# A transformer kernel of several blocks: pieces of 3, 3, 4 for ten-tile layers, another order at the mixer's joints, and six head pairs normed earlier

## The diff under test

It does four things. Ten-tile layers are cut into pieces of 3, 3 and 4 tiles. In the mixer, the root and the normalisation of heads 0 and 1 come after the last group's exponents and weights, the second output piece's high part is cut there too, and heads 2 and 3 are both turned after the third strip. Behind the mixer's output, each tile's sum of squares comes before the adding of the tile ahead of it, and the squares of x come later on ScalarE, in the first feed-forward too. In the recurrence, the buffers of the core lie in the memory of the operands, the variances are summed in two banks (pairs 0 to 5, pairs 6 and 7), pairs 0 to 5 are normed, gated and cut in the last stretch, and the first piece of `rwkv_wo` is cut there; pairs 6 and 7 follow inside the projection.

```diff
 def last_splits(kt_all):
-    return splits(kt_all, kt_all % 4 or 4)
+    return splits(kt_all) if kt_all % 4 == 0 else [(0, 3), (3, 3), (6, 4)]
...
     for t in range(NB):                       # out_tokens_vector
         gain(1, t)
+        if tag == "mix":
+            sum_squares(t)
         if t:
             add_x(t - 1)
-        sum_squares(t)
-        gain_kept(1, t)
+        if tag != "mix":
+            sum_squares(t)
+            gain_kept(1, t)
...
         if cg:                                # out_tokens_scalar
+            if t == 2 and tag != "2":
+                square_x_scalar(k, tag, 0)
             act.wait_ge(*s.post_rstd.at((tag, "sum", t)))
...
-            if t and tag != "2":
-                square_x_scalar(k, tag, t - 1)
...
-    square_x_scalar(k, tag, NB - 1)           # turn_back_scalar
+    for t in range(1, NB):
+        square_x_scalar(k, tag, t)
...
-def core_memory(k, ctx):
+def core_memory(k):
...
+    k.GM = [[masked(hh), masked(hl)], [masked(wh[1]), masked(wl[1])]]
+    k.BK = [hh[:, n * T:(n + 2) * T].rearrange("p (x c t) -> p x c t", x=2, c=NB) for n in (3, 6)]
+    k.XT = [heads(hl[:, n * T:(n + 2) * T]) for n in (3, 6)]
...
+EARLY = 6
+NORMS = 2 * EARLY + 3
...
+        if j == KT:                           # core_order
+            parts.append((norms(), NORMS))
...
+    def norms():                              # core_tensor
+        k.bank.give(("var", 0))
+        yield
+        yield
+        for j in range(EARLY):
+            norm_tile_tensor(k, j)
+            yield
+            yield
...
+def norm_tile_tensor(k, j):
+    b, n = j // EARLY, j % EARLY
+    out = take(k, ("rs", j), k.s.mixed, ("rs", j))
+    k.pe.wait_ge(*k.s.prep.at(("rs", b)))
+    k.pe.matmul(out[:, :], k.c("head_row", 16)[:, n * P:n * P + P], (k.RN, k.RN2)[b][:, :], start=True,
+                stop=True).then_inc(*k.s.prep_mm.tick(("rs", j)))
+
+def norm_tile_vector(k, j):
+    dve, s, o = k.dve, k.s, k.scratch[j % 6][:, :]
+    dve.wait_ge(*s.prep_mm.at(("rs", j)))
+    dve.scalar_tensor_tensor(out=o, in0=k.R[:, j, :], scalar=k.vec("rwkv_lnx_w", j), in1=k.bank["rs", j][:, :],
+                             op0=ALU.mult, op1=ALU.mult).then_inc(*s.mixed.tick(("rs", j)))
+    yield
...
+    dve.tensor_tensor(by_chunk(o), by_chunk(o), k.V[:, :, j * P:(j + 1) * P], ALU.mult).then_inc(*s.mixed.tick(("gated", j)))
+    if j % EARLY:
+        lower_tile_vector(k, j - 1)
+    yield
...
+    def norms():                              # core_vector
+        for half in range(2):
+            w = slice(half * T // 2, (half + 1) * T // 2)
+            dve.wait_ge(*s.rw_root.at(("var", 0)))
+            dve.reciprocal(k.RN[:, w], k.RN[:, w]).then_inc(*s.prep.tick(*([("rs", 0)] if half else [])))
+            yield
+        for j in range(EARLY):
+            yield from norm_tile_vector(k, j)
+        lower_tile_vector(k, EARLY - 1)
+        yield
...
+    def norms():                              # core_scalar
+        root_scalar_of_heads(k, 0)
+        yield
+        cut_hi(k, k.place["act"] + 1)
+        yield
+        for j in range(EARLY):
+            yield
+            upper_tile_scalar(k, j)
+            yield
...
+    cut_lo(k, k.place["pool"] + 1)            # core_gpsimd, at its end
...
+    def last_tiles(n):                        # rwkv_out_tensor: after the third strip
+        if n == 2:
+            for j in range(EARLY, KT):
+                norm_tile_tensor(k, j)
...
-        if n in (2, 3):                       # mixer_tensor
-            head_turned_tensor(k, n)
+        if n == 2:
+            head_turned_tensor(k, 2)
+            head_turned_tensor(k, 3)
...
         if g == 6:                            # mlstm_scalar
             load_post_gain(k, "mix", "norm_mix_post_2")
+        if g == NG - 1:
             root(0)
+            cut_hi(k, k.place["act"] + 1)
...
+        if g == NG:                           # mlstm_vector
+            normalise(0)
         if g >= 2:
             divide(g - 2)
-        if g == 7:
-            normalise(0)
```

More of the change, by code:

```diff
@@ L2098, in rwkv_gpsimd @@
             pool.memset(k.LT[1], 0.0).then_inc(*s.cleared.tick(("lt", 1)))
-def core_memory(k, ctx):
[L2105 to L2121, removed]
+def core_memory(k):
+    k.op_ctx.close()
+    with ExitStack() as ctx:
+        hh, hl = (k.sb(f"rw_over_{n}", [P, KT * T], F32, ctx)[:, :] for n in ("h_hi", "h_lo"))
+        wh, wl = ([k.sb(f"rw_over_{n}_{i}", [P, PIECE], F32, ctx)[:, :] for i in range(2)] for n in ("w_hi", "w_lo"))
+    k.open_operands()
+    if [p[0] for p in k.pieces].index("rwkv_wo") % 2:
+        wh, wl = wh[::-1], wl[::-1]
+    masked = lambda ap: ap[:, 0:3 * T].rearrange("p (n c t) -> p n c t", n=3, c=NB)
+    heads = lambda ap: ap.rearrange("p (c u t) -> p c u t", c=NB, u=2)
+    k.GM = [[masked(hh), masked(hl)], [masked(wh[1]), masked(wl[1])]]
+    k.BK = [hh[:, n * T:(n + 2) * T].rearrange("p (x c t) -> p x c t", x=2, c=NB) for n in (3, 6)]
+    k.XT = [heads(hl[:, n * T:(n + 2) * T]) for n in (3, 6)]
+    k.XC = [k.diag, by_chunk(hh[:, 5 * T:6 * T])]
+    k.XO = heads(hl[:, 5 * T:6 * T])
+    k.IX.append(heads(wh[0][:, 0:2 * T]))
+    k.MX = by_chunk(wh[0][:, 2 * T:2 * T + NB * HD])
+    k.W2.append(wh[0][:, 2 * T + NB * HD:2 * T + NB * HD + D - 2 * P])
+    k.AT.append(wl[0][:, 0:T])
+    k.SQ = wh[1][:, 3 * T:4 * T]
+    small = [wl[1][:, 3 * T + n * P:3 * T + (n + 1) * P] for n in range(4)]
+    k.ST, k.RH, k.SA = small[0:2], small[2], small[3]
+    k.RN2 = k.TWA[0:16, :]
 def mask(k, name):
@@ L2161, with core_order @@
 HEAD, FIRST, INVERT, STATES, REST, GATES = 15, 2, 3 * (LEVELS - SEED) + 2, 3 * NB + 2, 7, 2 * (KT - 1)
-def core_order(k, head, first, invert, states, rest, gates):
+EARLY = 6
+NORMS = 2 * EARLY + 3
+def core_order(k, head, first, invert, states, rest, gates, norms):
     for j in range(KT + 1):
@@ L2416, in core_tensor @@
     pe, s, c = k.pe, k.s, k.c
-    var = take(k, "var", s.rw_root, "var", keep=True)
+    var = {0: take(k, ("var", 0), s.rw_root, ("var", 0), keep=True)}
     def rest(j):
@@ L2520, in states @@
         pe.wait_ge(*s.state_act.at(("square", j)))
-        pe.matmul(var[0:16, :], c("head_col")[:, 16 - 2 * j:32 - 2 * j], k.SQ[:, :], start=(j == 0),
-                  stop=(j == KT - 1)).then_inc(*s.varied.tick(j))
+        b, n = j // EARLY, j % EARLY
+        if b not in var:
+            var[b] = take(k, ("var", b), s.rw_root, ("var", b), keep=True)
+        pe.matmul(var[b][0:16, :], c("head_col")[:, 16 - 2 * n:32 - 2 * n], k.SQ[:, :], start=(n == 0),
+                  stop=j in (EARLY - 1, KT - 1)).then_inc(*s.varied.tick(j))
     def gates():
@@ L2528, in gates @@
             yield
-    core_order(k, head_tensor, first_tensor, invert, states, rest, gates)
-    gate_tile_tensor(k, KT - 1)
-    k.bank.give("var")
+    def norms():
[6 more added lines that the diff above has]
+            yield
+    core_order(k, head_tensor, first_tensor, invert, states, rest, gates, norms)
+    gate_tile_tensor(k, KT - 1)
+    k.bank.give(("var", 1))
+def norm_tile_tensor(k, j):
+    b, n = j // EARLY, j % EARLY
+    out = take(k, ("rs", j), k.s.mixed, ("rs", j))
+    k.pe.wait_ge(*k.s.prep.at(("rs", b)))
+    k.pe.matmul(out[:, :], k.c("head_row", 16)[:, n * P:n * P + P], (k.RN, k.RN2)[b][:, :], start=True,
+                stop=True).then_inc(*k.s.prep_mm.tick(("rs", j)))
@@ new lines, in norm_tile_vector @@
+def norm_tile_vector(k, j):
[4 more added lines that the diff above has]
+    yield
+    dve.wait_ge(*s.mixed.at(("rs", j)))
+    dve.wait_ge(*s.prep.at(("bv", j)))
+    dve.scalar_tensor_tensor(out=o, in0=o, scalar=k.vec("rwkv_lnx_b", j), in1=k.K[:, j, :], op0=ALU.add,
+                             op1=ALU.add).then_inc(*s.mixed.tick(("bonus", j)))
+    dve.wait_ge(*s.mixed.at(("bonus", j)))
+    dve.wait_ge(*s.gate.at(j))
+    dve.tensor_tensor(by_chunk(o), by_chunk(o), k.V[:, :, j * P:(j + 1) * P], ALU.mult).then_inc(*s.mixed.tick(("gated", j)))
+    if j % EARLY:
+        lower_tile_vector(k, j - 1)
+    yield
@@ new lines, in lower_tile_vector, with upper_tile_scalar, root_scalar_of_heads @@
+def lower_tile_vector(k, j):
+    k.dve.wait_ge(*k.s.h_hi.at(("rwkv_wo", j)))
+    k.dve.tensor_tensor(k.Hl[:, j, :], k.scratch[j % 6][:, :], k.Hh[:, j, :], ALU.subtract).then_inc(*k.s.h_lo.tick(("rwkv_wo", j)))
+def upper_tile_scalar(k, j):
+    k.act.wait_ge(*k.s.mixed.at(("gated", j)))
+    k.act.activation(k.Hh[:, j, :], k.scratch[j % 6][:, :], ACT.Copy).then_inc(*k.s.h_hi.tick(("rwkv_wo", j)))
+def root_scalar_of_heads(k, b):
+    act, s = k.act, k.s
+    act.wait_ge(*s.varied.at((EARLY - 1, KT - 1)[b]))
+    act.activation((k.RN, k.RN2)[b][:, :], k.bank["var", b][0:16, :], ACT.Sqrt, bias=k.c("eps")[0:16, 1:2],
+                   scale=1.0 / HD).then_inc(*s.rw_root.tick(("var", b)))
@@ L2609, in gates @@
             yield
-    core_order(k, head_vector, first_vector, invert, states, rest, gates)
-    dve.wait_ge(*s.rw_root.at("var"))
```

(37 more changed lines are left out.)

## The computation

```python
# first block, layer 1: the recurrence, its norm over each head of 64, gate, output projection
_, y = lax.scan(step, state0, ...)                       # 16 heads of 64
mean = jnp.mean(y, axis=-1, keepdims=True)
var = jnp.mean(jnp.square(y - mean), axis=-1, keepdims=True)
y = (y - mean) * lax.rsqrt(var + LNX_EPS) * lnx_w + lnx_b
out = (y + bonus).reshape(B, L, D) * g
return out @ w_o

# second block
h = swiglu(rmsnorm(x, norm_ffn1_pre), w_ffn1_in, w_ffn1_out)     # inner width 2816 = 22 tiles of 128
x = x + 0.5 * rmsnorm(h, norm_ffn1_post)
h = mixer(rmsnorm(x, norm_mix_pre), ...)   # conv half and mLSTM half (4 heads, 2 directions), @ w_out
x = x + rmsnorm(h, norm_mix_post)
h = swiglu(rmsnorm(x, norm_ffn2_pre), w_ffn2_in, w_ffn2_out)
x = x + 0.5 * rmsnorm(h, norm_ffn2_post)
```

## Baseline

| | before |
|---|---|
| median of 3 runs | 2590.8 us (2585.74 to 2594.95) |
| the profiled execution | 2595.03 us, span 2593.7 us |
| mean granted TensorE clock | 0.971 |
| TensorE matmul (PE) | 2432.4 us, 94% |
| weight load (PEld) | 1907.8 us, 74% |
| VectorE (DVE) | 979.0 us, 38% |
| ScalarE (ACT) | 853.4 us, 33% |
| GpSimd (POOL) | 1041.3 us, 40% |
| chain that ended last | PE 81%, DVE 9%, ACT 4%, issue 3%, POOL 2% |

### Its profile

One profiled execution on the slowest core, in us unless ns is written; L12 is line 12 of the kernel. 1 busy time (PEld: TensorE's weight loads), 2 busy tenths in 40 slices (PEclk: granted clock), 3 DMA queues, 4 the chain that ended last, 5 costly groups with the idle time before them and its releaser, 6 DMA issues.

```text
span 2593.7 us, 29954 instructions
## 1 busy us (share of the span) xinstructions
PE 2432.4 (94%) x12020; PEld 1907.8 (74%) x12020; DVE 979.0 (38%) x1649; ACT 853.4 (33%) x1299; POOL 1041.3 (40%) x576
## 2 busy tenths in 40 slices
PE   7988999999898899989999999999989987899998
PEld 5755788887556666657888877888778756788886
DVE  3674430221776666353202132212233553321222
ACT  3345441332333333233313333222233262422222
POOL 5577344343235333123444433444434412244433
PEclk8999999999899899989999999999999988999999
DMA  4210222322311322022223222233223201233321
GB/s 154 66 33 17 82 98 98 98 98 92 136 65 40 96 50 52 15 98 85 95 98 97 97 85 86 98 98 98 87 83 98 82 25 56 82 98 98 98 81 65
DMA packets 168082, 212.37 MB, mean 82 GB/s; under 512 B 30661, under 2 KB 97818, under 8 KB 167610
## 3 DMA queue, kind: packets, MB, share of 16 engines
q1 hardware_dynamic: 166096, 205.91, 25.2%
q10 hardware_dynamic: 1850, 4.55, 0.6%
HBM read 201.26 MB, written 9.97 MB: 81 GB/s over the span
## 4 chain that ended last, share of the span: by engine, by line
PE 81%; DVE 9%; ACT 4%; issue 3%; POOL 2%; DMA 0%; ACTq 0%; DVEq 0%; SPq 0%; POOLq 0%
PE bank L540 23%; PE bank L542 23%; PE bank L541 23%; PE bank L2334 1%; DVE score L938 1%; POOL prob L1060 1%; DVE top L935 1%; PE bank L2463 1%; POOL w_lo L523 1%; PE bank L3043 1%; DVE h_lo L664 1%; DVE ssq L696 1%; ACT w_hi L492 1%; DVE scratch L1836 1%; DVE x_t L1511 1%
## 5 line engine op out<-in xcount | busy, mean ns | idle before, releaser
L523 POOL TENSOR_TENSOR w_lo<-raw,w_hi 128x2048 fp32r<-128x2048 f32 (+2 forms) x174 | 790.2, 4543 | 1278.1 <-ACT w_hi L492 1278.1
L540 PE MATMUL bank<-h_hi,w_lo 128*128 128x512 f32 x1768 | 706.7, 400 | 31.7 <-DVE h_lo L664 15.5
L542 PE MATMUL bank<-h_hi,w_hi 128*128 128x512 f32 x1768 | 694.4, 393 | 0.0
L541 PE MATMUL bank<-h_lo,w_hi 128*128 128x512 f32 x1768 | 694.2, 393 | 0.0
L492 ACT ACTIVATE w_hi<-raw 128x2048 fp32r<-128x2048 f32 (+2 forms) x174 | 327.2, 1882 | 770.8 <-PE bank L542 770.8
L540 PEld LDWEIGHTS bank<-h_hi,w_lo 128*128 128x128 f32 x1768 | 335.6, 190 | 130.5 <-issue 32.2
L541 PEld LDWEIGHTS bank<-h_lo,w_hi 128*128 128x128 f32 x1768 | 335.9, 190 | 72.0 <-issue 3.6
L542 PEld LDWEIGHTS bank<-h_hi,w_hi 128*128 128x128 f32 x1768 | 335.2, 190 | 71.0
L540 PE MATMUL bank<-u_hi,w_lo 128*128 128x512 f32 x512 | 199.2, 389 | 0.0
L541 PE MATMUL bank<-u_lo,w_hi 128*128 128x512 f32 x512 | 199.2, 389 | 0.0
L542 PE MATMUL bank<-u_hi,w_hi 128*128 128x512 f32 x512 | 199.2, 389 | 0.0
(11 more groups left out here) (457 smaller groups left out, 3019.1 us busy)
## 6 DMA issues: line engine op xcount, KB each, us to landing
raw<-in_w_ffn_in SPq DMA_DIRECT2D x88, 512.0 KB, 4.8
raw<-in_mlp_w_up SPq DMA_DIRECT2D x32, 1024.0 KB, 5.3
raw<-in_mlp_w_down SPq DMA_DIRECT2D x32, 1024.0 KB, 5.0
raw<-in_w_ffn_out SPq DMA_DIRECT2D x20, 1024.0 KB, 5.0
raw<-in_rwkv_w_rkv SPq DMA_DIRECT2D x12, 1024.0 KB, 5.0
raw<-in_w_mix_in SPq DMA_DIRECT2D x12, 1024.0 KB, 5.1
raw<-in_dsa_w_in SPq DMA_DIRECT2D x8, 1024.0 KB, 5.3
raw<-in_dsa_w_o SPq DMA_DIRECT2D x8, 512.0 KB, 6.2
```

Source lines behind the costliest of these rows:

```text
L523: pool.tensor_tensor(k.Wl[w][:, 0:n], raw[:, 0:n], k.Wh[w][:, 0:n], ALU.subtract).then_inc(*s.w_lo.tick(i))
L540: pe.matmul(out, wl, xh, start=first, stop=False)
L541: pe.matmul(out, wh, xl, start=False, stop=False)
L542: return pe.matmul(out, wh, xh, start=False, stop=last)
```

## Expected

With TensorE busy for 94% of the span, time could come only from its waits and slow-clocked stretches. 9 + 16.7 + 13.7 = 39 us, less a tenth for new waits, 35 us: 2555 us, range 2543 to 2571 us.

## On the chip

Change in run time: -0.45%.

The changed kernel took 2578.08 us (median of 5 runs, 2577.91 to 2579.97) against 2590.8 us before: a ratio of 0.9955, 95% interval 0.9941 to 0.997. It is faster by 0.45%, some 12.7 us where 35 us were forecast.

The account below looks back on a forecast made before the run.

Parts of the forecast that it names:

- 9 us at the recurrence's end: Recurrence into projection: 19 us before dense matmuls, less 10 us for stretch growth and last pairs; about 9 us gained.
- 16.7 us in the mixer: Mixer: shorter waits before the second output piece, for weights and before turning back, plus 2 us of clock; 16.7 us.
- 13.7 us in the ten-tile layers: Ten-tile layers: three-tile pieces remove 10.7 us of waits for cut weights, and 3 us of slow clock.
- I let that stretch grow by 7 us: Recurrence's last stretch, 31 us: six pairs' norms and the first weight piece's cut lengthen it by 7 us.
- The rest of the step: Projection after the recurrence: it pays 3 us for the last two pairs.
- Queueing between the states' links: Recurrence: norm steps and cut delay states' copies, 4 to 5 us per pair; with GpSimd stalls 2600 us; slower: chance 0.02.
- The wait of 7.9 us before the second output piece: Mixer: the wait is for a late cut that now comes earlier; 7.5 us gained, and 2 us of slow clock.
- that before turning back: Behind the mixer: the 9.4 us wait loses the squares of earlier tiles and becomes some 4.7 us.
- the longest wait for weights: Mixer: 8.7 us holding a root with two table loads and a normalisation, which move behind; 2.5 us counted.
- the earlier cut on GpSimd would stall VectorE: Mixer: a possible stall, for which only 2.5 us was counted from the longest wait for weights.
- 10.7 were foreseen: Ten-tile layers: waits for cut weights, 5.5 us on ScalarE and 5.2 us on GpSimd, all go; 10.7 us.
- 3 us of clock: Ten-tile layers: slow-clocked time gained besides the waits for cut weights; 3 us.

Follow-up runs that it names:

- The kernel with early roots: The changed kernel, but root and reciprocal of the first six pairs are done one stretch earlier; 2572.5 us.
- the one with early roots and 128 rows: The changed kernel with root and reciprocal one stretch earlier and the six norm matmuls over 128 rows, 112 of zeros; 2548.4 us.

## Afterwards

### Why the prediction was wrong

The prediction summed three gains, 9 us at the recurrence's end, 16.7 us in the mixer and 13.7 us in the ten-tile layers, took a tenth off, and came to 2555 us. The kernel took 2578.1 us, 7 us above the range. One of the three had the wrong sign.

- **The step that failed: "I let that stretch grow by 7 us".** The norms of six head pairs were moved into the recurrence's last stretch, and I priced each matmul they bring at 1.1 us, at full clock, beside work that would keep its pace. That price came from another matmul, with as many columns but over 128 rows. From the first gate tile to the last pair's mean the stretch grew from 26.8 to 59.3 us, as TensorE's granted clock was 0.50 (1.2 GHz) in it instead of 1.00 (2.4 GHz). A norm took 2.0 to 2.1 us, a gate matmul that was there before 2.08 us instead of 1.12, and the state matmuls slowed too, so the expected gain of 9 us became a loss of 12.7 us by the two traces. With the mixer and ten-tile part alone the kernel took 2564.4 us, so the recurrence's part cost about 14 us by the medians. The trace of the kernel before had the price: there the norm matmuls of eight pairs took 13.45 us behind a wait of 1.43 us, 1.7 us each, at a granted clock of 0.51 although TensorE was busy for 10 us of 10. The rest of the step held: from the last pair's mean to the first dense matmul of the projection 8.2 us passed instead of 26.3.
- **The main cause: the norm matmuls contract over 16 of TensorE's 128 rows.** With the changed kernel left as it was but for these six matmuls, which then ran over 128 rows, 112 of them with zero weights, the time fell from 2578.1 to 2550.2 us, the stretch from 59.3 to 34.9 us, a growth of 8.1 us where 7 were forecast, and the clock was back at 1.00 some 3 us after its fall. The dense matmuls of the projection then began 12.4 us sooner after the first gate tile than in the kernel before. So the step was right about the work and wrong about the clock.
- **The rival, the wait.** At the head of the stretch TensorE waits 1.2 us for a root and a reciprocal. With that wait put there by itself the clock fell for 16 us, and the stretch took 35.7 us (one run). Taken away with the 16-row matmuls kept, it gave only 5.6 us (2572.5 us), and the clock fell all the same as the first of them came. It can start the fall; it doesn't explain the 60 us.
- **Queueing between the states' links**, the way to a slower kernel that the prediction named, is small. The stretch did grow by 5.4 us a pair, near the 4 to 5 us named for that way, but by the clock: with all steps in place and the clock at 1.00 for all of the stretch, or all but 3 us, it grew by 5 to 8 us for six pairs. With the norm matmuls left out, a VectorE step held up by GpSimd's cut did reach TensorE, as a wait of 1.90 us, and the clock fell behind it for some 30 us (2554.4 us). So the low clock can come without the 16-row matmuls too.
- **The clock and busy time.** TensorE was busy for 56.9 of the 60 us at 0.50, and for 27 of 31 us in the same stretch before, at 1.00. The Trainium skill, in "TensorE: Matmul & The Clock Gate", section "The HAM clock gate", says that a monitor sets the clock by how busy TensorE has been of late. Taken by the busy time of the profile, that rule would have given the stretch its full clock and the kernel about the 2550 us that the 128-row run took; the measurement differs.
- **The mixer was forecast well:** 16.7 us foreseen, 16.6 us gained between its first cut rows and the turning back. The wait of 7.9 us before the second output piece is gone, that before turning back fell from 9.4 to 4.4 us (4.7 foreseen), and the longest wait for weights gave 4.5 us, from 8.7 to 4.2, where I counted 2.5. That the totals agree to 0.1 us is luck in part: that wait gave 2 us more than counted, and two new waits, of 1.0 and 0.8 us, took some of it back. I had feared that the earlier cut on GpSimd would stall VectorE on the way to those weights. It began only as the last of those weights were made, did not slow them (0.89 us as before), and hit the normalisation behind them: two steps that had taken 1.29 us together took 5.37 us beside a cut of 5.30 us, and cost TensorE a wait of 0.79 us. Timeline of the changed kernel:

```profile
2146.95 5.30 POOL L523 TENSOR_TENSOR w_lo<-raw,w_hi 128x2048 fp32r<-128x2048 f32 x1 [2.27 <-ACT w_hi L492]
2146.99 0.89 DVE L3360 TENSOR_TENSOR scratch<-scratch,mx_u 128x128 f32<-128x128 f32 x4
...
2148.03 5.37 DVE L3385 TENSOR_TENSOR mx_y<-mx_y,mx_squares 128x512 f32<-128x512 f32 x2
```

  The Trainium skill, in "SBUF — State Buffer", section "SBUF: two separate sides", calls the ports that VectorE and GpSimd share an exclusive lock held for a whole instruction. This trace agrees: the normalisation ended 1.2 us after the cut, about what its two steps take by themselves.
- **The ten-tile layers were forecast well too:** 13.7 us foreseen, and 14.7 us gained in the two parts of the program that hold them (8.2 and 6.5): TensorE's idle time fell by 9.9 us there, where 10.7 were foreseen, and its busy time by 4.8 us, with the same matmuls, where 3 us of clock were foreseen. With pieces of 3, 3 and 4 tiles TensorE waits for no cut weights in either layer, where it had waited 2.6 and 2.6 us, and 2.9 and 2.6 us.

What stays open: the norms were tried over 16 and 128 rows only, so where between them the clock holds isn't shown, nor which property of the narrow matmuls it follows. Few rows alone don't decide it: each gate tile has a matmul over 32 rows, in the kernels that kept a clock of 1.00 as well, and the norms of the last two pairs, over 16 rows, ran at full clock between the projection's dense matmuls (1.98 us for both, clock 1.00).

### What to carry to other kernels

Price an instruction from its own rows in the trace, with the granted clock beside them, and not from one that looks alike. Before moving narrow matmuls into a stretch of small ones, price the whole stretch at half clock as a rival, and look at the granted clock of the stretch, not at TensorE's busy share, once it has run. Where a small product over a few rows must go between others, filling the contraction to 128 rows with zero weights took no more time here (1.08 us against 1.12) and was worth 28 us. Cut a layer's weights so that no piece is used up faster than the next can be cut.

### What the runs showed of the hardware

- Six f32 matmuls with 16 rows and 512 columns, among gate and state matmuls, went with a granted clock of 0.50 for up to 60 us at a busy share of 95%; the same six over 128 rows, with no wait at the head, went with 1.00.
- Eight such matmuls in a row, in the kernel before, went with 0.51 while TensorE was busy for 10 of 10 us. Two of them between dense matmuls, in the changed kernel, went with 1.00.
- A wait of 1.1 to 1.2 us at the head of the same stretch was followed by 16 us at 0.50 when no norm matmuls came behind it (one run), by about 3 us when norms over 128 rows did, and by 60 us when norms over 16 rows did.
- The kernel with early roots, whose clock came back for a few us within the stretch, took 2566.0 to 2576.7 us in five runs; the changed kernel, at 0.50 throughout, took 2577.9 to 2580.0 us in five, and the one with early roots and 128 rows 2545.9 to 2550.6 us in four. That the clock makes the spread isn't shown.
